# Sums of squares from token-major tiles on ACT, in place of a tree of additions on POOL

## What was changed

The sums of squares are taken from tiles with one token per partition (`x_d`), loaded once more at the beginning, into two buffers: the one in which `sq` was, and a new one. ACT squares such a tile in place and sums along the row in the same instruction. The tree, its buffers, and the four matmuls are gone; DVE's scaling of a tile waits for the tile and no longer for its square. The four loads stand in SP's queue after the four pieces of the second group of query weights; the third and fourth wait for the first and second square. Two squares stand on ACT after two casts of these weights, two after four.

```diff
+            def x_tok_load(t):
+                if t < 2:
+                    wait(sp, own_ssq, t)
+                else:
+                    sp.wait_ge(squared, t - 1)
+                sp.dma_start(x_tok[t % 2][:, :], x_d[t]).then_inc(x_tok_landed[t % 2], 16)
...
+                if what[:2] == ("wide", W_Q + 1):
+                    x_tok_load(what[2])
...
-            for n, t in enumerate(START_ORDER):
-                pool.wait_ge(squared, n + 1)
...
-                pool.tensor_tensor(tree[:, 0:width], sq[:, 0:width], sq[:, width:2 * width], ALU.add).then_inc(tree_steps, 1)
-                for step in range(1, TREE):
...
-                    pool.tensor_tensor(to, tree[:, 0:width], tree[:, width:2 * width], ALU.add).then_inc(tree_steps, 1)
+            pool.wait_ge(x_landed[START_ORDER[0]], 16)
+            pool.wait_ge(params_landed, 16)
+            x_gain(pool, 0, 0)
+            x_gain(pool, 0, 1)
...
-            def x_square(n):
...
-                nc.scalar.activation(by_block(sq[:, :]), x_raw(START_ORDER[n]), ACT.Square).then_inc(squared, 1)
+            def tokens_square(t):
+
+                act.wait_ge(x_tok_landed[t % 2], 16 * (t // 2 + 1))
+                nc.scalar.activation(x_tok[t % 2][:, :], x_tok[t % 2][:, :], ACT.Square, accum_out=ssq_t[:, t:t + 1]).then_inc(squared, 1)
...
             for n in range(1, TB):
-                if n + 1 < TB:
-                    x_square(n + 1)
                 x_high(n)
-            w_high(W_Q + 1, AHEAD)
+            w_high(W_Q + 1, AHEAD[:2])
+            tokens_square(0)
+            tokens_square(1)
+            w_high(W_Q + 1, AHEAD[2:])
+            tokens_square(2)
+            tokens_square(3)
             root(1, P, TB)
...
             for n in range(1, TB):
-                dve.wait_ge(squared, n + 1)
+                dve.wait_ge(x_landed[START_ORDER[n]], 16)
                 x_gain(nc.vector, n, 0)
...
             w_low(W_Q + 1, AHEAD)
-            dve.wait_ge(ssq_done, 1)
-            inverse_rms(1, ps[:, BANK_SSQ, GQ:GQ + TB], rs_t[:, :])
+            dve.wait_ge(squared, TB)
+            inverse_rms(1, ssq_t[:, :], rs_t[:, :])
...
-            pe.wait_ge(tree_steps, TREE * TB)
-            for t in range(TB):
-                last = nc.tensor.matmul(ps[:, BANK_SSQ, GQ + t:GQ + t + 1], acc[:, t, :], ones[:, 0:1].bitcast(F32), start=True, stop=True)
-            last.then_inc(ssq_done, 1)
             queries(1)
```

More of the change, by code:

```diff
@@ L95 @@
 WARM_UP, WARM_GAP = 16, 4
-TREE = 4
 def load_order():
@@ L192, in trunk @@
         rs_1 = sb("rs_1", [P, 1])
+        ssq_t = sb("ssq_t", [P, TB])
         rsn = sb("rsn", [P, 3, TB])
@@ L205, in trunk @@
         with ExitStack() as layer0:
+            with ExitStack() as start:
+                x_tok = [sb(f"x_tok{i}", [P, D], F32, start) for i in range(2)]
+                sq = x_tok[1]
+                xq = sb("xq", [P, KT, Q], F32, start)
             zm = sb("z_masked", [P, 2, ZB], F32, layer0)
             sp_ = sb("softplus_sb", [P, 2, ZB], F32, layer0)
[L208 to L212, removed]
             a_ = [sb(f"a{g}", [P, 2, 2, ZB], F32R, layer0) for g in range(GROUPS - 1)]
@@ L247, in trunk @@
         own_squared, own_ssq, ssq_1_done = sem("own_squared"), sem("own_ssq"), sem("ssq_1_done")
-        squared, tree_steps, ssq_done = sem("squared"), sem("tree_steps"), sem("ssq_done")
+        squared = sem("squared")
+        x_tok_landed = [sem(f"x_tok_landed{i}") for i in range(2)]
         rs_steps, rs_root = sem("rs_steps"), sem("rs_root")
@@ L401, in _ @@
                                pattern=[[-1, P]], channel_multiplier=1).then_inc(consts, 1)
-            for n, t in enumerate(START_ORDER):
-                pool.wait_ge(squared, n + 1)
[L405 to L410, removed]
-                pool.tensor_tensor(tree[:, 0:width], sq[:, 0:width], sq[:, width:2 * width], ALU.add).then_inc(tree_steps, 1)
-                for step in range(1, TREE):
-                    width //= 2
-                    pool.wait_ge(tree_steps, TREE * n + step)
-                    to = tree[:, 0:width] if step < TREE - 1 else acc[:, t, :]
-                    pool.tensor_tensor(to, tree[:, 0:width], tree[:, width:2 * width], ALU.add).then_inc(tree_steps, 1)
+            pool.wait_ge(x_landed[START_ORDER[0]], 16)
+            pool.wait_ge(params_landed, 16)
+            x_gain(pool, 0, 0)
+            x_gain(pool, 0, 1)
             def w_low_parts(w):
@@ L449, in xq_high @@
                 nc.scalar.copy(xqh[:, tiles, :], xq[:, tiles, :]).then_inc(xq_hi, 1)
-            def x_square(n):
-                act.wait_ge(x_landed[START_ORDER[n]], 16)
-                act.wait_ge(own_ssq, 1)
-                wait(act, tree_steps, TREE * (n - 1) + 1)
-                nc.scalar.activation(by_block(sq[:, :]), x_raw(START_ORDER[n]), ACT.Square).then_inc(squared, 1)
+            def tokens_square(t):
+                act.wait_ge(x_tok_landed[t % 2], 16 * (t // 2 + 1))
+                nc.scalar.activation(x_tok[t % 2][:, :], x_tok[t % 2][:, :], ACT.Square, accum_out=ssq_t[:, t:t + 1]).then_inc(squared, 1)
             def x_high(n):
@@ L531, in _ @@
             root(0, Q, 1)
-            x_square(0)
             qp_high(0, 0)
@@ L536, in _ @@
             qp_high(0, 2)
-            x_square(1)
             qp_high(0, 3)
             for n in range(1, TB):
-                if n + 1 < TB:
-                    x_square(n + 1)
                 x_high(n)
-            w_high(W_Q + 1, AHEAD)
+            w_high(W_Q + 1, AHEAD[:2])
[4 more added lines that the diff above has]
+            tokens_square(3)
             root(1, P, TB)
```

## The computation

```python
def rmsnorm(x, g):
    xf = x.astype(jnp.float32)
    y = xf * lax.rsqrt(jnp.mean(xf * xf, axis=-1, keepdims=True) + EPS)
    return (y * g.astype(jnp.float32)).astype(x.dtype)

def stick_breaking_mixer(xn, w_in, w_out):
    q, k, v, gate = jnp.split(xn @ w_in, 4, axis=-1)
    ...
        z = jnp.einsum('bqhd,bkhd->bhqk', q[:, lo:hi], k[:, :hi]) * scale
    ...
    return (o * jax.nn.silu(gate)) @ w_out

def reference(x, ...):
    for i in range(DEPTH):          # DEPTH = 2: stick_breaking_mixer, then short_conv_mixer
        xn = rmsnorm(x, norm_g[i])
        ...
        x = x + y.astype(x.dtype)
    return x
```

## Baseline

| what | value |
|---|---|
| time, median of 3 runs (lowest to highest) | 728.32 us (726.43 to 728.56) |
| span of the profiled execution, slowest core | 724.7 us |
| spans of all cores | 712.0 to 724.7 us |
| PE busy | 642.7 us (89%) |
| DVE busy | 474.1 us (65%) |
| ACT busy | 398.0 us (55%) |
| POOL busy | 169.1 us (23%) |
| cast of half a weight piece on ACT, mean | 1.047 us |
| bytes moved from 20 to 40 us | 335 GB/s |
| PE busy from 100 to 120 us, and from 120 to 140 us | 20.00 of 20 us each |

### Profiler output for the unedited kernel

One profiled execution on the slowest core, in us unless ns is written; L12 is line 12 of the kernel. 1 busy time (PEld: TensorE's weight loads), 2 busy tenths in 40 slices (PEclk: granted clock), 3 DMA queues, 4 the chain that ended last, 5 costly groups with the idle time before them and its releaser, 6 DMA issues. The chain is left out here.

```text
span 724.7 us, 9545 instructions; the slowest of 8 cores (712.0 to 724.7 us)
## 1 busy us (share of the span) xinstructions
PE 642.7 (89%) x3896; PEld 514.2 (71%) x3896; DVE 474.1 (65%) x572; ACT 398.0 (55%) x476; POOL 169.1 (23%) x76
## 2 busy tenths in 40 slices
PE   7998999999998999999999959977887988797675
PEld 6798689989995999999899636445444545454453
DVE  4579855351566432525223549999899899799885
ACT  5564654440655563525233448777667667675662
POOL 0375000000003010000100113352444435335431
PEclk9979999999998999999999979999999999999987
DMA  8992877380666356575599999999999999899000
GB/s 264 336 312 63 262 256 232 107 263 38 195 193 213 156 173 236 178 265 203 197 314 345 325 336 349 340 345 348 323 338 345 326 344 345 310 321 327 15 7 14
DMA packets 32435, 178.60 MB, mean 246 GB/s; under 512 B 3012, under 2 KB 11332, under 8 KB 11844
## 3 DMA queue, kind: packets, MB, share of 16 engines
q1 hardware_dynamic: 27872, 173.06, 71.1%
q10 hardware_dynamic: 4520, 4.94, 2.2%
HBM read 177.46 MB, written 0.52 MB: 246 GB/s over the span
## 5 line engine op out<-in xcount | busy, mean ns | idle before, releaser
L306 DVE TENSOR_TENSOR w_low<-ring,w_high 128x1024 fp32r<-128x1024 f32 x96 | 133.3, 1413 | 48.4 <-ACT w_high L436 48.0
L436 ACT CAST w_high<-ring 128x1024 fp32r<-128x1024 f32 x112 | 115.4, 1047 | 45.7 <-PE ps L1049 28.4
L436 ACT CAST w_high<-late_ring 128x1024 fp32r<-128x1024 f32 x102 | 103.9, 1048 | 41.6 <-PE ps L1049 25.0
L306 DVE TENSOR_TENSOR w_low<-late_ring,w_high 128x1024 fp32r<-128x1024 f32 x78 | 116.3, 1527 | 14.3 <-ACT w_high L436 13.9
L306 POOL TENSOR_TENSOR w_low<-ring,w_high 128x1024 fp32r<-128x1024 f32 x16 | 43.4, 2713 | 312.6 <-ACT w_high L436 312.6
L1049 PE MATMUL ps<-w_high,x_split 128*68 128x512 f32 x256 | 84.2, 411 | 15.1 <-DVE w_low L306 13.3
L306 POOL TENSOR_TENSOR w_low<-late_ring,w_high 128x1024 fp32r<-128x1024 f32 x24 | 68.9, 2870 | 114.4 <-ACT w_high L436 114.4
L1224 PEld LDWEIGHTS ps<-u,ring 128*128 128x128 f32 x512 | 77.1, 191 | 7.3 <-DMA ring<-w_v 1.1
L1115 PEld LDWEIGHTS ps<-q_scaled,ring 128*128 128x128 f32 x512 | 73.6, 201 | 9.3 <-DMA ring<-w_k 4.2
L1115 PE MATMUL ps<-q_scaled,ring 128*128 128x68 f32 x512 | 71.6, 275 | 4.1 <-DMA ring<-w_k 3.5
L1064 PE MATMUL ps<-w_high,x_split 128*128 128x512 f32 x128 | 56.6, 442 | 20.6 <-DVE w_low L306 11.5
(11 more groups left out here) (147 smaller groups left out, 1319.6 us busy)
## 6 DMA issues: line engine op xcount, KB each, us to landing
ring<-w_wide SPq DMA_DIRECT2D x56, 1024.0 KB, 10.9
late_ring<-w_wide SPq DMA_DIRECT2D x51, 1024.0 KB, 14.7
extra_ring<-w_wide SPq DMA_DIRECT2D x21, 1024.0 KB, 15.0
ring<-w_k SPq DMA_DIRECT2D x16, 1024.0 KB, 8.0
ring<-w_v SPq DMA_DIRECT2D x16, 1024.0 KB, 7.3
x_landing<-x_t SPq DMA_DIRECT2D x4, 1024.0 KB, 15.5
x_landing<-x_d ACTq DMA_DIRECT2D x4, 1024.0 KB, 6.4
xq<-x_q SPq DMA_DIRECT2D x2, 272.0 KB, 5.6
```

What stands on the lines that cost most here:

```text
L306: return engine.tensor_tensor(wl[:, n % SPLITS, :], raw_part(w, i), wh[:, n % SPLITS, :].bitcast(F32), ALU.subtract)
L436: nc.scalar.copy(wh[:, n % SPLITS, :], raw_part(w, i)).then_inc(w_hi, 1)
```

## Measured

Slower: a run takes 1.2% more time than it did.

The changed kernel takes 736.51 us (median of 4 runs, 734.95 to 736.91) against 727.65 us (4 runs, a fourth being added to the three of the table before; 726.43 to 728.56): a ratio of 1.0118, with a 95% interval of 1.0091 to 1.0145. It is slower, by about 9 us.

A forecast was written before the change was run, and what follows sets the result against it. The prediction took DVE's scaling and splitting of token tiles, slowed by POOL's tree, as the bound; scores about 5 us sooner, but weight subtraction 4.7 us later, left a delay of about 5 us: 733 us, between 728.5 and 737.5.

The forecast's parts named there:

- The gain: DVE's token-tile splits: without the tree two slowed pairs give back 6.3 us; first scores end about 5 us sooner, near 67.5.
- the end of the splits: On DVE, the splits of the token tiles were to end near 61 us instead of 68.5.
- The order of the queue: SP's queue: third tile waits for ACT's first square, last weight piece and fourth tile behind it, wasting room from 60 to 66 us.
- when the sums are ready: On ACT, the last square ends near 78 us; the next weight subtraction on DVE begins near 80.7 us, 4.7 us later.
- the landing: Third tile lands 6.4 us after issue, near 70 us; weight piece and fourth tile follow at 3.1 us each, to 76.
- A term left out: At TensorE after four weight parts: idling of some 8 us was forecast, with no price for a lower clock afterwards.
- The sum: Whole kernel: next weight subtraction 4.7 us later, delay about 5 us, giving 733 us; slower had chance 0.75.
- the delay would be kept: After the second queries TensorE is nearly full for long, so the delay of about 5 us stays to the end.

## Review

### Why the prediction was right in its direction, and where its sizes were off

- *Main cause.* The kernel became slower because the last two token-major tiles land too late. The load of the third waits in SP's queue for the first square, which stood on ACT behind all casts of x and two weight casts. On the slowest core it went out at 67.2 us, the sums were read at 82.7 us instead of 73.3 on the profiled core before, and TensorE stood still for 10.79 us. With the first square alone moved ahead, with all bytes and squares kept, the kernel took 1.0026 times the time before (0.9997 to 1.0054) instead of 1.0118 times (1.0091 to 1.0145). With the third and fourth load left out it took 0.9984 times.
- *The gain.* The prediction said that the tree slows DVE's subtractions, and that without it the first scores would end about 5 us sooner, near 67.5 us. The saving held: from the second tile's subtractions to the end of the splits 11.6 us went by instead of 19.6, 8.0 us less where 7.5 were forecast, and TensorE's first scores run from 49.54 to 70.32 us, 20.8 us, instead of from 45.47 to 72.43, 27.0 us: 6.2 us less. The scores began 4.1 us later, so their end came only 2.1 us sooner, at 70.3 us. With no sums at all the kernel took 0.9894 times the time before, so this gain reaches the end where nothing takes it back. The Trainium skill (GPSIMD Engine Reference, Specifications) lists the SBUF interfaces of GpSimd, which ran the tree, as shared with VectorE, with contention for instructions that have two inputs in SBUF; the trace agrees: a pair of such subtractions took 5.58 us beside the tree and takes 2.36 us without it.
- *The order of the queue.* The prediction said that the room in the transfers is wasted, since third tile, weight piece and fourth tile stand behind the first square. That held: 141 and 152 GB/s in the two windows from 60 to 72 us, and full transfers after that (a busy share of 1.01 and 0.99 to 84 us). The weight piece itself did no harm: with the waits kept and only the two tiles left out the ratio was 0.9975 (0.9940 to 1.0010).
- *The step that failed: when the sums are ready.* The prediction had the last square end near 78 us; on the slowest core it ended at 82.61. Of these 4.6 us, 3.7 are the end of the splits, put at 61 us and measured at 64.65. DVE finished the last part of the first absorbed queries, after which these splits begin, at 50.8 us, where the profiled core before had finished it at 46.7. Of these 4.1 us, 2.3 were there ahead of the stage that the change acts in: the first queries were read at 27.61 us, against 25.34, the earliest of the eight cores before (25.34 to 27.68). Another 1.0 us came until TensorE began on the last key weights (42.69 against 39.40), and 0.8 us came with their products: they took 7.10 us, with a granted clock of 0.50 from 44 to 48 us, against 6.32 before, and 3.79 us on the three cores of the changed kernel where that clock stayed at 1.00. That moment scatters in every kernel: 44.0 to 48.2 us before, 44.8 to 50.8 after, 44.7 to 49.4 with no sums. The first added load of the slowest core went out at 42.74 us, when these products had begun; whether the added loads of the other cores had a part was not tried. The sum was made from the rows of one core, and the slowest core sets the time. The rest, about 1 us, is the landing: 13.5 us from the issue of the third load to the fourth square, where 12.6 were reckoned.
- *A term left out.* The prediction saw that TensorE would idle some 8 us after four weight parts, but put no price on the clock. It stood still for 10.79 us, after which the granted clock was 0.50 (1.2 of 2.4 GHz) from 84 to 90 us, a product of the second queries took 0.63 us instead of 0.40, and from the sums to the read of these queries 12.5 us went by instead of 11.1: 1.3 us more. DVE's wait for TensorE ahead of that read, 2.85 us instead of 1.53, is longer by the same 1.3 us.
- *The sum.* The prediction had the sums, and the next weight subtraction behind them, 4.7 us later. On the mean of the eight cores that held: the sums were read 4.9 us later (78.8 against 73.9 us), and the second queries 5.9 us later. But the cores spread further than before, and the slowest sets the time: from latest core to latest core the second queries end 8.5 us later (95.2 against 86.7), from profiled core to profiled core 10.8, and the kernel 8.9. That 8.5 lies so near 8.9 is in part chance: before, the core with 86.7 was not the slowest (a span of 716.0 us; 724.7 on the one with 84.4). The forecast of 5 us was right in sign and mechanism, and too small by the start of the splits on the slowest core, the landing and the clock; the 736.51 us lie near the upper end of its range. That the delay would be kept, since TensorE is full for long afterwards, held: its waits from 140 to 400 us came to 4.1 us, and to 4.5 us before.

### What to carry to other kernels

Follow a new load not only to its bytes but through the queue that issues it: a load that waits for a buffer holds everything behind it, and it starts when the engine that frees the buffer comes to that point in its program, not when the transfers have room. Take work off an engine that slows another only together with a place for its replacement that is ready earlier than the old one was; here 6 us were gained in the scores and more was lost behind them. Make the sum for the slowest core: here the second queries came 5.9 us later on the mean of the cores, and 8.5 us later on the latest.

### What the runs showed of the hardware that had not been expected

The scatter of the cores grew on its way. After the change the splits ended between 58.6 and 64.65 us, a spread of 6 us, but the sums were read between 73.1 and 82.7, a spread of 9.6 us; before the change that read was spread over 3.3 us (72.3 to 75.6). Cores that came early also had faster transfers: core 1 went from the issue of the third load to the fourth square in 9.9 us (61.18 to 71.05), core 5 in 14.5 us (65.08 to 79.62); the three cores that issued it first took 9.9 to 12.1 us, the other five 13.1 to 14.5. The rates say the same: core 1 moved 426 GB/s from 66 to 72 us, core 6 moved 272 GB/s from 72 to 78 us, with its transfers busy all the time in both cases. The Trainium skill (HBM Reference, Specifications (TRN2)) says that two cores share a memory domain, and that one alone reaches about 425 GB/s. The 426 GB/s of core 1 are as high as that; but core 0 moved 201 GB/s in the same stretch of its own span, so that core 1 had a domain to itself is not shown, and the 272 GB/s are not explained by any run here.
